# A hybrid encoder layer: the output projection as plain products, the second norm's root moved behind the MLP, MLP operands made in halves

## The chip, the cores and the metric

One core of a Trainium2 chip runs the whole layer in one launch. The metric is the device time of that launch in microseconds (us); lower is better. Engines are named as in the profile: PE (TensorE matmuls), PEld (its weight loads), DVE (VectorE), ACT (ScalarE), POOL (GpSimd), SP (SyncE, which issues most DMAs here).

## The reference, cut to what matters

640 tokens (512 of a prompt, 128 of eight samples), D = 1024. The change lies in the last third of the layer; what comes before (input projection, sparse attention, RWKV-7 mixing) is untouched.

```python
mixed = jax.nn.sigmoid(ga) * z_a + jax.nn.sigmoid(gb) * z_b     # z_a, z_b: the branch projections
x = x + mixed @ p['w_out']                                      # output projection, 1024 x 1024
h2 = rms_norm(x, p['norm2_g'])                                  # root of the mean square per token
x = x + jnp.square(jax.nn.relu(h2 @ p['w_ff1'])) @ p['w_ff2']   # first and second MLP matrix, 1024 x 4096
y = rms_norm(x, norm_f_g)
```

## The kernel before

**Layout.** Arrays lie by channel: 8 tiles of 128 channels on the partitions, 640 tokens along the free axis, in two halves of 320 (`TOKENS`). Weights come in units of 128 x 512. Every matmul is done three times in a rounded float format: high x high, low x high, high x low, where "high" is the rounded operand (made by ACT or POOL) and "low" is the rest, operand minus high (made by DVE or POOL). I call the making of the low part a rest.

**Plain products.** `gemm` (lines 859 to 874) multiplies one unit by 640 tokens: four blocks of 128 rows, three matmul pairs each (384 and 256 columns). The branch stage uses it: per output tile c one unit for the RWKV branch and one for attention. POOL splits each unit into high and low (lines 762 to 770), two units ahead of PE; SP loads four ahead.

**Product groups.** From the output projection on, products are done by a Strassen-Winograd scheme. A group G treats a pair of output tiles by both token halves as a 2x2 product of 512-row blocks: seven products of 512 x 128 by 320 tokens instead of eight. Groups 0 to 3 are the output projection, 4 to 19 the first MLP matrix (`FF1`), 20 to 35 the second (`FF2`, in four quarters of four groups; a quarter is a quarter of the 4096 hidden channels). Each product needs a weight operand (A11, A12, A21, A22 or one of the sums S1 to S4, formed by DVE in `block_sum` and rounded by ACT in `product_high`, five products ahead; rests by POOL, for products 1 and 2 by DVE) and a token operand (B11, B22, B21, or one of the sums T1 to T4, formed by DVE).

**Order.** Each engine has its own loop over G and n (the product), with waits on semaphores: `p_used` counts finished products. What an engine does behind product (G, n) stands in its loop in order, so a waiting instruction holds all behind it. Tables say behind which product an operand of the second matrix is summed (`SUM_AT`), rounded (`HIGH_AT`), and its rest made (`REST_AT` on DVE, `POOL_REST_AT` on POOL). PE waits for a PSUM bank until its last content has been read: three banks in turn within a group, two sets of banks in turn between groups.

**Output projection.** DVE multiplies the branch results by the gates and adds them (`merged`), then forms the T operands of it and their rests (lines 2659 to 2695), and with the block sums of group 0 in between; ACT rounds (`merged_parts`). PE can begin group 0 only after the last tile, product by product. DVE adds the products into x1 (`add_out`). Meanwhile ACT scales pieces of x1 by the norm's weight into `hx`, DVE forms T1 to T4 of it and rests (`h_sum`, `h_rest`, `h_after`).

**First matrix.** The norm's root is not in the operands. ACT squares x1, DVE adds the squares, PE averages them over channels behind group 5, ACT and DVE (`newton`) make `rstd2`. ACT copies products 0, 1, 2 and 6 from PSUM to `hid_raw`, DVE adds 3, 4 and 5 (`add_hidden`). `hidden_scale` (line 2787) then does relu and the factor `rstd2` in one DVE operation per piece, ACT squares. The last quarter's pieces are scaled and squared behind products of groups 25 to 28 (`SCALE_AT`).

**Second matrix.** DVE sums (`hidden_sum`) and makes rests (`hidden_rest`) of 128 x 1280 elements in one instruction each; POOL makes two of seven rests. DVE adds all seven products into x1 (half of which, `x1_late`, was saved to memory in the first matrix and read back in group 21).

**End.** ACT squares the finished tiles, DVE adds the squares, PE averages, ACT and DVE make the root, DVE scales, SP and ACT store.

Of the kernel before, what the change touches and what calls it, by code (L numbers as in the profile page):

```python
# [121 lines left out]
HIGH_AT = ({(19, n): (0, n) for n in range(PRODUCTS)} | {(23, n): (1, n) for n in range(PRODUCTS)}
           | {(25, 0): (2, N_B21), (25, 1): (2, N_B22), (26, 0): (2, N_T3), (27, 0): (2, N_B11), (27, 1): (2, N_T1),
              (27, 2): (2, N_T2), (27, 3): (2, N_T4)}
           | {(29, 0): (3, N_B11), (29, 1): (3, N_B21), (29, 2): (3, N_B22), (29, 4): (3, N_T1), (29, 6): (3, N_T3),
              (30, 4): (3, N_T2), (30, 6): (3, N_T4)})
REST_AT = {(19, 2): (0, N_B11), (19, 3): (0, N_T1), (19, 6): (0, N_T2), (20, 0): (0, N_T3), (20, 1): (0, N_T4),
           (23, 1): (1, N_B11), (23, 3): (1, N_T1), (23, 6): (1, N_T2), (24, 0): (1, N_T3), (24, 1): (1, N_T4),
           (27, 1): (2, N_B11), (27, 3): (2, N_T1), (27, 6): (2, N_T2), (28, 0): (2, N_T3), (28, 1): (2, N_T4),
           (29, 6): (3, N_B11), (30, 6): (3, N_T1), (31, 0): (3, N_T2), (31, 3): (3, N_T3), (31, 6): (3, N_T4)}  # L130
# [2856 lines left out]
```

## Time and profile before

| | before |
|---|---|
| median of 3 runs | 1130.23 us (1128.4 to 1131.87) |
| profiled execution: time | 1129.91 us |
| profiled execution: span, first to last instruction | 1128.1 us |
| busy: PE, PEld | 1053.1 us (93%), 984.8 us (87%) |
| busy: DVE, ACT, POOL | 840.4 us (74%), 515.8 us (46%), 592.1 us (52%) |
| mean granted clock of TensorE | 0.982 of full speed |

A busy share is an average over stages with different limits. What counts is, stage by stage, whether PE works without a gap, and if not, which engine's work ended last before it went on.

### The profile page before, as it was taken

To read this page: it belongs to the slowest core of one execution; us is meant where nothing else is said; L and a number is where in the kernel's file an instruction comes from. 1 tells how busy PE (TensorE), PEld (TensorE's weight loads), DVE (VectorE), ACT (ScalarE), POOL (GpSimd) and SP (SyncE) were. 2 spreads that over 40 slices of the span, in tenths; PEclk is the share of its full clock that TensorE was granted. 3 is DMA by queue.
4 is the path that set the end of the run, shared out by engine and by line. 5 is a ranking of instruction groups with operands and counts; after the bars stand their busy time and mean duration, and the time that the engine had idled before them with its cause. 6 is when DMAs were issued, how large, how long until landed. Compare 5 with 4: busy or idle time off the path is not lost.

```text
span 1128.1 us, 24020 instructions
## 1 busy us (share of the span) xinstructions
PE 1053.1 (93%) x9437; PEld 984.8 (87%) x9445; DVE 840.4 (74%) x1407; ACT 515.8 (46%) x1026; POOL 592.1 (52%) x525
## 2 busy tenths in 40 slices
PE   9999999999999999999997988999999899959895
PEld 7978999988888898888997878899999898859895
DVE  7972778965764986652579798778779878998765
ACT  6343345433334333333413556555656646535353
POOL 7832576743221466332376345445556968565841
PEclk9999999999999999999999899999999999989998
DMA  7443542300002322222332212332232322212222
GB/s 251 105 85 64 95 112 66 121 20 19 25 4 87 108 58 65 76 75 67 133 85 64 76 61 63 134 86 90 76 94 85 119 88 75 76 38 81 70 76 93
DMA packets 48509, 92.04 MB, mean 82 GB/s; under 512 B 6632, under 2 KB 11120, under 8 KB 47952
## 3 DMA queue, kind: packets, MB, share of 16 engines
q1 hardware_dynamic: 43792, 80.50, 23.2%
q10 hardware_dynamic: 4608, 10.04, 4.4%
q8 instruction: 75, 1.23, 0.5%
q14 instruction: 34, 0.28, 0.1%
HBM read 81.37 MB, written 9.15 MB: 80 GB/s over the span
## 4 chain that ended last, share of the span: by engine, by line
PE 68%; DVE 19%; POOL 5%; issue 5%; ACT 2%; DMA 1%; SPq 0%; DVEq 0%; ACTq 0%; POOLq 0%
PE wk L1549 16%; PE acc L1549 14%; PE acc L876 13%; PE acc L877 8%; PE wk L1036 3%; POOL p_lo L846 2%; POOL hid_lo L852 1%; DVE h_lo L2738 1%; DVE score L2306 1%; PE acc L1086 1%; DVE max L2300 1%; DVE invs L2448 1%; PE acc L1111 1%; POOL w_lo L846 1%; DVE xT L2243 1%
## 5 line engine op out<-in xcount | busy, mean ns | idle before, releaser
L766 POOL TENSOR_TENSOR w_hi<-w_raw,ones_w 128x32 fp32r<-128x32 f32 x98 | 36.2, 369 | 214.9 <-PE acc L877 188.7
L769 POOL TENSOR_TENSOR w_lo<-w_raw,w_hi 128x512 fp32r<-128x512 f32 x98 | 142.5, 1454 | 8.2
L846 POOL TENSOR_TENSOR p_lo<-w_raw,p_hi 128x512 fp32r<-128x512 f32 x54 | 79.6, 1474 | 100.9 <-ACT p_hi L2001 100.9
L876 PE MATMUL acc<-h_hi,w_hi 128*128 128x384 f32 x292 | 105.7, 362 | 0.6 <-ACT gt L1898 0.6
L876 PE MATMUL acc<-h_lo,w_hi 128*128 128x384 f32 x292 | 98.7, 338 | 0.0
L876 PE MATMUL acc<-h_hi,w_lo 128*128 128x384 f32 x292 | 98.7, 338 | 0.0
L846 POOL TENSOR_TENSOR w_lo<-w_raw,w_hi 128x512 fp32r<-128x512 f32 x36 | 52.5, 1461 | 65.8 <-ACT w_hi L2001 65.8
L877 PE MATMUL acc<-h_lo,w_hi 128*128 128x256 f32 x292 | 81.5, 279 | 0.0
L877 PE MATMUL acc<-h_hi,w_lo 128*128 128x256 f32 x292 | 81.5, 279 | 0.0
L877 PE MATMUL acc<-h_hi,w_hi 128*128 128x256 f32 x292 | 81.5, 279 | 0.0
L2787 DVE SCALAR_TENSOR_TENSOR hid_raw<-hid_raw,rstd 128x320 f32<-128x320 f32 x64 | 74.9, 1224 | 0.0
L846 POOL TENSOR_TENSOR p_lo<-w_sum,p_hi 128x512 fp32r<-128x512 f32 x43 | 65.7, 1532 | 13.9 <-ACT p_hi L2001 13.7
L767 POOL TENSOR_SCALAR w_hi<-w_raw 128x480 fp32r<-128x480 f32 x98 | 71.7, 732 | 0.1
L876 PEld LDWEIGHTS acc<-h_hi,w_hi 128*128 128x128 f32 x292 | 54.9, 188 | 8.3 <-issue 4.8
L877 PEld LDWEIGHTS acc<-h_hi,w_hi 128*128 128x128 f32 x292 | 55.0, 188 | 0.4
L877 PEld LDWEIGHTS acc<-h_lo,w_hi 128*128 128x128 f32 x292 | 54.9, 188 | 0.0
L877 PEld LDWEIGHTS acc<-h_hi,w_lo 128*128 128x128 f32 x292 | 54.9, 188 | 0.0
L876 PEld LDWEIGHTS acc<-h_hi,w_lo 128*128 128x128 f32 x292 | 54.8, 188 | 0.0
L876 PEld LDWEIGHTS acc<-h_lo,w_hi 128*128 128x128 f32 x292 | 54.8, 188 | 0.0
L846 POOL TENSOR_TENSOR w_lo<-w_sum,w_hi 128x512 fp32r<-128x512 f32 x29 | 48.7, 1681 | 10.8 <-ACT w_hi L2001 10.7
L1549 PE MATMUL acc<-hid_hi,p_hi 128*128 128x320 f32 x132 | 41.8, 317 | 8.8 <-DVE x L2711 4.9
L816 POOL TENSOR_TENSOR merge<-br,e_masks 128x512 f32<-128x512 f32 x19 | 24.0, 1271 | 48.5 <-PE acc L1086 27.6
(552 smaller groups left out, 3704.7 us busy)
## 6 DMA issues: line engine op xcount, KB each, us to landing
w_raw<-w SPq DMA_DIRECT2D x224, 256.0 KB, 2.7
a_even<-w SPq DMA_DIRECT2D x18, 256.0 KB, 3.0
line_scratch<-line ACTq DMA_DIRECT2D x8, 384.0 KB
xT<-xT SPq DMA_DIRECT2D x4, 640.0 KB, 7.0
x<-xT ACTq DMA_DIRECT2D x1, 2560.0 KB, 9.3
bias_p<-line_scratch SPq DMA_DIRECT2D x8, 256.0 KB, 3.9
kc<-k_cache SPq DMA_DIRECT2D x8, 256.0 KB, 2.6
vc<-v_cache SPq DMA_DIRECT2D x8, 256.0 KB, 2.7
```

The source lines that it names most:

```text
L766: nc.gpsimd.tensor_tensor(hi[:, s, 0:LEAD], w_raw[:, r, 0:LEAD], ones_w[:], ALU.mult).then_inc(w_high, 1)
L767: nc.gpsimd.tensor_scalar(hi[:, s, LEAD:], w_raw[:, r, LEAD:], 1.0, 1.0, ALU.mult, ALU.mult).then_inc(w_high, 1)
L769: nc.gpsimd.tensor_tensor(lo[:, s, :], w_raw[:, r, :], hi[:, s, :].bitcast(F32), ALU.subtract).then_inc(w_split, 1)
L816: nc.gpsimd.tensor_tensor(merge[n % 2][:], br[i % 2][:, :, 0, :], over_heads(m, NH), ALU.mult).then_inc(merge_set, 1)
L846: nc.gpsimd.tensor_tensor(lo, factor(G, FACTOR[n]), hi.bitcast(F32), ALU.subtract).then_inc(pool_low, 1)
L852: nc.gpsimd.tensor_tensor(hid_lo[quarter][n][:], hid_raw[quarter][n][:], hid_hi[quarter][n][:].bitcast(F32), ALU.subtract).then_inc(hid_re ...
L876: mm(out[:, 0:CUT], w_, x_[:, k0 + b, 0:CUT], start=go, stop=end)
L877: done = mm(out[:, CUT:T], w_, x_[:, k0 + b, CUT:T], start=go, stop=end)
L1036: return mm(out, lhsT, rhs, start=start, stop=True, skip_group_check=True)
L1086: done = mm(acc[half(c), p, j * HD:(j + 1) * HD], merge[m % 2][half(c), 4 * p + j, :], invs[i % 2][half(c), p, 0, j, :], start=True, stop= ...
L1549: done = mm(bank(G, BANK[n]), w_[:, b * P:(b + 1) * P], x_, start=FIRST[n] and b == 0 and m == 0, stop=b == 3 and m == 2, skip_group_check ...
L2787: V.scalar_tensor_tensor(x, x, 0.0, rstd2[:, TOKENS[half]], ALU.max, ALU.mult).then_inc(hid_scaled, 1)
```

## The change

1. **Output projection plain.** 16 units by `gemm`, in the tile order 0, 4, 1, 5, ... (`OUT_ORDER`), so that a pair of tiles that the first matrix's operands need together is done one after the other. `merged` is no longer summed into T operands: ACT rounds it with the factor 0.5, DVE makes one rest per tile. Groups are renumbered: first matrix 0 to 15, second 16 to 31.
2. **h2 operands in PSUM.** Behind each tile ACT writes the scaled pieces of x1 to free PSUM banks, DVE forms T1 to T4 there with one scalar_tensor_tensor each and makes the rests.
3. **Root on the second matrix's sum.** relu(h r)^2 = r^2 relu(h)^2, so `hidden_scale` goes; ACT does Relu and Square, and the sum over the second matrix, in `ff_out`, is multiplied by the squared `rstd2` and added to x1 at the end (`scale_out` on POOL for two pairs of tiles, `scale_pair` and `form_last` on DVE for the others, `form_pair` for the addition). The first quarter of the second matrix is evicted like the first matrix: four copies by ACT, three additions by DVE.
4. **x1 goes to memory** whole (8 tiles in place of 4) and is read back by SP at the start of group 28 of the new count.
5. **Halves.** Sums and rests of the second matrix's operands, on DVE and POOL, are two instructions of 128 x 640 in place of one of 128 x 1280; the semaphore is raised by the second. The tables have new places.

```diff
-FF1, FF2, END = 4, 20, 36
+OUT_ORDER = [c for b in range(4) for c in (b, b + 4)]
+FF2, ADDS, END = 16, 20, 32
...
+SUM_AT = {(6, 0): (0, N_T1), (6, 6): (0, N_T3), (7, 0): (0, N_T2), (7, 6): (0, N_T4),
+          (17, 0): (1, N_T1), (17, 6): (1, N_T3), (18, 0): (1, N_T2), (18, 6): (1, N_T4),
+          (21, 0): (2, N_T1), (21, 6): (2, N_T3), (22, 0): (2, N_T2), (22, 6): (2, N_T4),
+          (25, 0): (3, N_T1), (25, 6): (3, N_T3), (26, 0): (3, N_T2), (26, 6): (3, N_T4)}
+HIGH_AT = ({(15, n): (0, n) for n in range(PRODUCTS)} | {(19, n): (1, n) for n in range(PRODUCTS)}
+           | {(21, 2): (2, N_B21), (21, 4): (2, N_B22), (22, 2): (2, N_T3), (23, 0): (2, N_B11), (23, 1): (2, N_T1),
+              (23, 2): (2, N_T2), (23, 4): (2, N_T4)}
+           | {(25, 2): (3, N_B21), (25, 4): (3, N_B22), (26, 0): (3, N_T1), (26, 2): (3, N_B11), (26, 4): (3, N_T3),
+              (27, 0): (3, N_T2), (27, 2): (3, N_T4)})
+REST_AT = {(15, 1): (0, N_B11), (15, 3): (0, N_T1), (15, 6): (0, N_T2), (16, 0): (0, N_T3), (16, 2): (0, N_T4),
+           (19, 1): (1, N_B11), (19, 3): (1, N_T1), (19, 6): (1, N_T2), (20, 0): (1, N_T3), (20, 3): (1, N_T4),
+           (22, 3): (2, N_T3), (23, 1): (2, N_B11), (23, 3): (2, N_T1), (23, 6): (2, N_T2), (24, 0): (2, N_T4),
+           (26, 3): (3, N_T1), (27, 0): (3, N_B11), (27, 1): (3, N_T3), (27, 3): (3, N_T2), (27, 6): (3, N_T4)}
+POOL_REST_AT = {(16, 0): (0, N_B21), (16, 4): (0, N_B22), (20, 0): (1, N_B21), (20, 4): (1, N_B22),
+                (23, 4): (2, N_B21), (23, 6): (2, N_B22), (27, 4): (3, N_B21), (27, 6): (3, N_B22)}
...
-                if G == FF1 + 4:
+                if G == 4:
                     sp.wait_ge(sq_ready, 2 * KD)
-                    sp.dma_start(x1_saves, x1[:, 4:, :]).then_inc(x1_in, 16)
-                if G == FF2 + 1:
+                    sp.dma_start(x1_saves, x1[:]).then_inc(x1_in, 16)
+                if G == FF2 + 13:
                     sp.wait_ge(x1_in, 32)
-                    sp.wait_ge(p_used, product(FF2 - 1, 3) + 1)
+                    sp.wait_ge(p_used, product(FF2 + 12, 0))
                     sp.dma_start(x1_late[:], x1_saves).then_inc(x1_in, 16)
                 sp.wait_ge(w_summed, summed(G - 1, S4))
                 sp.wait_ge(pool_low, pool_count(G - 1, 3))
                 load_block(G, A12)
...
+            for pos in range(KD):
+                if pos < 2:
+                    pe.wait_ge(branch_read, 2 * (KD - 2) + pos + 1 + SEED)
+                else:
+                    pe.wait_ge(acc_read, 2 * (pos - 1))
+                for half in range(2):
+                    gemm(U_OUT + 2 * pos + half, tile_acc[pos % 2], half == 0, half == 1, m_hi, m_lo, 4 * half,
+                         each=([op_low], 4 * half) if pos == 0 else None)
...
+            def h_raw(b, n, tile, half):
+
+                x = h_bank(n)
+                do(A(x, x1[:, tile, TOKENS[half]], ACT.Copy, scale=v("g2", tile)))
+                do.settle()
+                high(h2_hi[n][:, b, :], x, op_high)
...
+            def copy_out(G, n):
+
+                if G == 12 and n == 0:
                     act.wait_ge(x1_in, 32)
+                A(out_piece(G, n), bank(G, BANK[n]), ACT.Relu if G < FF2 and n == 6 else ACT.Copy).then_inc(act_read, 1)
+
+            def hidden_square(G, n):
+
+                x = out_piece(G, n)
+                if n == 6:
+                    act.wait_ge(act_read, 4 * G + 4)
+                else:
+                    act.wait_ge(dve_read, 3 * G + n - 2)
+                    do(A(x, x, ACT.Relu))
+                    do.settle()
+                A(x, x, ACT.Square).then_inc(hid_sq, 1)
...
+                if pos % 2 == 0:
+                    add_x1(pos, 0)
+                    dve.wait_ge(acc_read, 2 * pos + 1)
+                    dve.wait_ge(op_high, h_part(b, N_B11))
+                    h_sum(b, N_T1, b, 1, v("g2", b), N_B11, ALU.subtract)
+                    h_rest(b, N_B11)
+                    dve.wait_ge(op_summed, h_sum_count(b, N_T1))
+                    h_rest(b, N_T1)
...
-                V.tensor_tensor(hid_lo[quarter][n][:], hid_raw[quarter][n][:], hid_hi[quarter][n][:].bitcast(F32),
-                                ALU.subtract).then_inc(op_low, 1)
+                for two in (slice(0, 2), slice(2, 4)):
+                    done = V.tensor_tensor(hid_lo[quarter][n][:, two, :], hid_raw[quarter][n][:, two, :],
+                                           hid_hi[quarter][n][:, two, :].bitcast(F32), ALU.subtract)
+                done.then_inc(op_low, 1)
...
+            def form_pair(g):
+
+                x = x1_late[:, 2 * g:2 * g + 2, :]
+                V.tensor_tensor(x, x, ff_out[g // 2][:, 2 * (g % 2):2 * (g % 2) + 2, :], ALU.add).then_inc(y_formed, 1)
...
+            def form_last(n):
+
+                c, cols = (6, 7, 6, 7)[n - 3], TOKENS[n in (4, 5)]
+                dve.wait_ge(out_read, added(END - 1) + n + 1)
+                x, y = out_tile(c)[:, cols], x1_late[:, c, cols]
+                do(V.tensor_tensor(x, x, rstd2[:, cols], ALU.mult))
+                do.settle()
+                V.tensor_tensor(y, y, x, ALU.add).then_inc(y_formed, 1)
...
+                    if G == 2 and n == 0:
+                        dve.wait_ge(rms_root, 2)
+                        newton(rstd2[:], newton2[:], var2[:], 0.0, None)
                         do.settle()
+                        do(V.tensor_tensor(rstd2[:], rstd2[:], rstd2[:], ALU.mult))
...
+                    if FF2 + 12 < G < END - 1 and n == 6:
+                        g = G - FF2 - 13
+                        dve.wait_ge(x1_in, 48)
+                        dve.wait_ge(op_low_p, 8 + g + 1)
+                        form_pair(g)
+                    if G == END - 1 and n == 0:
+                        scale_pair(2)
+                        form_pair(2)
+                    if G == END - 1 and n >= 3:
+                        form_last(n)
```

## Rows read from the trace of the kernel before

**Rows 1.** Stage table: window, length, busy (count) of five engines, granted clock, DMA share, GB/s.

```profile
552.70:609.00 56.30, 55.83 (x378) 55.20 (x377) 45.92 (x56) 12.10 (x25) 39.02 (x44) 1.00 0.38 122
609.00:686.30 77.30, 58.92 (x362) 56.21 (x360) 68.64 (x110) 42.77 (x87) 31.27 (x23) 0.91 0.22 62
735.00:860.00 125.00, 125.00 (x855) 125.00 (x854) 100.05 (x135) 75.02 (x162) 69.15 (x51) 1.00 0.29 86
966.20:1022.46 56.26, 41.95 (x254) 40.75 (x254) 52.08 (x61) 24.54 (x42) 33.07 (x18) 0.88 0.19 60
1022.46:1034.80 12.34, 12.34 (x86) 12.34 (x86) 9.51 (x16) 8.33 (x11) 6.95 (x5) 1.00 0.28 77
```

**Rows 2.** Timeline of PE: start, duration, line, operands; idle before it and what ended it.

```profile
566.67 0.34 PE L876 MATMUL acc<-rw_hi,w_hi 128*128 128x384 f32 x1
...
609.01 0.31 PE L1549 MATMUL acc<-m_hi,p_hi 128*128 128x320 f32 x1
...
621.78 0.64 PE L1549 MATMUL acc<-m_hi,p_hi 128*128 128x320 f32 x1 [9.09 <-DVE x L2708]
```

**Rows 3.** Chain of waits, merged: start, duration, what. One row is one product group.

```profile
724.62 12.31 PE wk L1549 x84
...
860.03 12.31 PE acc L1549 x84
...
901.63 12.32 PE wk L1549 x84
...
953.83 12.39 PE wk L1549 x84
...
1022.46 12.34 PE wk L1549 x84
...
1064.53 12.31 PE acc L1549 x84
...
1101.46 12.32 PE wk L1549 x84
```

**Rows 4.** Line 1549: first matrix's matmuls, shortest/median/longest ns, first and last start.

```profile
L1549 PE MATMUL acc<-h_hi,p_hi x132: 302/309/555, 686.3 to 871.7; 128*128 128x320 f32 x132
```

**Rows 5.** Groups by form, from 621 us: count, busy us, mean ns, idle before.

```profile
L2787 DVE SCALAR_TENSOR_TENSOR hid_raw<-hid_raw,rstd 128x320 f32<-128x320 f32 x64 | 74.9, 1224 | 0.0
L2805 DVE TENSOR_TENSOR hid_lo<-hid_raw,hid_hi 128x1280 fp32r<-128x1280 f32 x20 | 39.6, 1979 | 0.0
L2001 ACT ACTIVATE hid_hi<-hid_raw 128x1280 fp32r<-128x1280 f32 x28 | 35.4, 1264 | 0.7 <-DVE hid_raw L2798 0.7
L2798 DVE TENSOR_TENSOR hid_raw<-hid_raw,hid_raw 128x1280 f32<-128x1280 f32 x16 | 28.2, 1764 | 1.7 <-issue 1.6
L852 POOL TENSOR_TENSOR hid_lo<-hid_raw,hid_hi 128x1280 fp32r<-128x1280 f32 x8 | 27.6, 3452 | 1.6 <-ACT hid_hi L2001 1.6
L846 POOL TENSOR_TENSOR p_lo<-w_raw,p_hi 128x512 fp32r<-128x512 f32 x53 | 77.8, 1469 | 100.9 <-ACT p_hi L2001 100.9
L2114 ACT ACTIVATE hid_raw<-hid_raw 128x320 f32<-128x320 f32 x64 | 26.5, 461 | 2.8 <-DVE hid_raw L2787 2.8
L2106 ACT ACTIVATE hid_raw<-acc 128x320 f32<-128x320 f32 x32 | 13.9, 434 | 15.2 <-PE acc L1549 15.2
```

**Rows 6.** Timeline of DVE: the same operation at its slowest and undisturbed.

```profile
991.79 4.17 DVE L2805 TENSOR_TENSOR hid_lo<-hid_raw,hid_hi 128x1280 fp32r<-128x1280 f32 x1
...
1035.58 1.49 DVE L2805 TENSOR_TENSOR hid_lo<-hid_raw,hid_hi 128x1280 fp32r<-128x1280 f32 x1
```

**Rows 7.** Chain of waits behind the last product: addition, first scaled pieces.

```profile
1113.81 0.50 DVE x_late L2711
...
1117.09 1.56 DVE x L2883 x2
```

**Rows 8.** DMA issues of the page: tensors, queue, count, KB each, us to landing.

```profile
w_raw<-w SPq DMA_DIRECT2D x224, 256.0 KB, 2.7
...
x<-xT ACTq DMA_DIRECT2D x1, 2560.0 KB, 9.3
```

More of the change, by code:

```diff
@@ L122 @@
[L122 to L130, printed above, removed]
@@ L150, in operand_free @@
     return product(FF2 + 8, 0)
-def sum_free(quarter, n):
-    return {0: {N_T1: 0, N_T3: 0, N_T2: product(FF2 - 1, 0) + 1, N_T4: product(FF2 - 1, 1) + 1}[n]}.get(
-        quarter, product(FF2 + 4 * (quarter - 1), 0))
+SUMS = 2 * (KD - 1)
 LEAD = 32
@@ L221, in stream_at @@
         return U_GATE + 6 * c + 5 - k
+    if U_OUT <= u < U_FF:
+        pos, half = divmod(u - U_OUT, 2)
+        return U_OUT + 2 * OUT_ORDER[pos] + half
     return u
@@ L721, in _ @@
                     load_v(d - S_FIRST + 1)
+            for u in range(U_OUT, U_FF):
+                if u == U_FF - RAW:
+                    sp.wait_ge(w_split, u - RAW + 1)
+                    sp.dma_start(a22_even[:], dram["w"][block_row(0, A22)]).then_inc(block_in[A22], 16)
+                load_at(u)
             def load_block(G, r):
@@ L1997, in _ @@
             act.dma_start(x1[:], dram["xT"]).then_inc(x1_in, 16)
+            for c in range(KD):
+                act.wait_ge(merged_set, c + 1)
+                A(m_hi[:, c, :], merged[:], ACT.Copy, scale=0.5).then_inc(op_high, 1)
             def high(dst, src, signal):
@@ L2172, in _ @@
-                    if G > FF2 + 12 and n < 2:
-                        y_done(2 * (G - FF2 - 13) + n)
+                            A(var2[:, TOKENS[half]], bank(half, 2), ACT.Identity, bias=eps_c[:, 0:1]).then_inc(rms_read, 1)
+                        act.wait_ge(rms_read, 3)
+                        A(rstd2[:], var2[:], ACT.Abs_reciprocal_sqrt).then_inc(rms_root, 1)
+                    if G < FF2 and n in (4, 5):
+                        hidden_square(G, n - 1)
+                    if 0 < G <= FF2 and n in (0, 2):
+                        hidden_square(G - 1, 5 if n == 0 else 6)
@@ L2694, in _, with add_x1, h_sum @@
-            block_sum(0, S4)
-            def add_out(G, n):
-                g = G if G < FF1 else (G - FF2) % 4
-                second = n in (1, 4, 6)
-                c = g + 4 * second if G < FF1 else 2 * g + second
-                half = n in (1, 2, 4, 5)
-                if n == 0:
+            def add_x1(pos, half):
+                x = x1[:, OUT_ORDER[pos], TOKENS[half]]
+                V.tensor_tensor(x, x, tile_acc[pos % 2][:, TOKENS[half]], ALU.add).then_inc(acc_read, 1)
+            def h_sum(b, n, tile, half, weight, other, op):
+                V.scalar_tensor_tensor(h_bank(n), x1[:, tile, TOKENS[half]], weight, h_bank(other), ALU.mult, op
+                                       ).then_inc(op_summed, 1)
@@ L2740, in h_after @@
[L2740 to L2770 removed]
+                V.tensor_tensor(x, x, bank(G, BANK[n]), ALU.add).then_inc(out_read, 1)
```

498 lines of the change are left out of this document (195 added, 303 removed).

## The prediction

> **What bounds the kernel now.** Read first the stage table [rows 1]: TensorE (PE) is busy throughout the last 560 us, except in two stretches. From 609.0 to 686.3 it works 58.9 of 77.3 us, from 966.2 to 1022.5 42.0 of 56.3 us. So I price PE's own work first, and then what holds it up.
>
> PE's pace comes from two views. In the branch stage [rows 2] the work of tile 2 starts at 566.67 and the first product after tile 7 at 609.01: 12 weight units in 42.34 us, 3.53 us per plain unit (640 columns). In the chain of waits [rows 3] a group of seven products (84 matmuls of 320 columns) takes 12.31 us wherever PE is not held.
>
> The group starts give the losses [rows 3]. Out projection, groups 0 to 3: from 609.01 to 686.3 [rows 2, 4], 77.3 us for 4 x 12.31 = 49.2: 28.1 lost. There the reader is to see the first matmul at 621.78 after 9.1 us of idleness, taking 0.64 us where the one at 609.01 took 0.31 [rows 2], and VectorE (DVE) busy 68.6 of 77.3 us [rows 1]: it forms the Strassen operands of `merged` and then of h2. The mean granted clock of the stretch is 0.91 [rows 1]; part of it ran at 1.2 instead of 2.4 GHz after the idleness. Groups 4 to 6: 686.3 to 724.62, 38.3 for 36.9: 1.4 lost, at the root. Groups 7 to 18 lose nothing (860.03 starts group 18). Groups 19 and 20, the seam between the two matrices: 872.34 to 901.63: 4.7 lost. Groups 21 to 24: 52.2 for 49.2: 3.0. Groups 25 to 28: 68.6 for 49.2: 19.4. Groups 29 to 31: 42.1 for 36.9: 5.1. Groups 32 to 34 lose nothing. Together 33.6 us in the two matrices. The 19.4 has one owner: DVE, busy 52.1 of 56.3 us [rows 1], does twelve of the `hidden_scale` operations there beside sums and rests. From PE's end (1113.78) to the span's end lie 14.3 us [rows 3, 7].
>
> **Part 1, plain out projection.** Removed: 28 products, their weight sums and roundings, and the Strassen operands of `merged`. Added: 16 plain units, 16 x 3.53 = 56.4 us on PE. What feeds them must be hidden. POOL splits 14 units and rounds twice in the branch stage (44 operations, 39.0 us, [rows 1]): less 2 x 1.5 [rows 5], 2.6 us per unit, under 3.53. DVE has 45.9 of 56.3 us of work there now and loses the forming of four sums per pair; new are one sum, one rounded difference and ACT's rounding per tile. The last tile's difference is needed by unit 1's fourth block, 3.53 + 2.6 = 6.2 us after the branch ends; its chain (product 0.8, sum 0.8, ACT 0.7, difference 0.8, each estimated by the 0.78 of a 128x640 operation [rows 7]) takes about 3.3, up to 5. So no wait there. If that cover were gone, it would cost the 2 us by which the chain overran.
>
> In the new stage DVE does, per pair of tiles (14.1 us of PE), four additions, four sums and seven rests of 320 columns: 15 x 0.5 = 7.5 us by the 0.50 of such an addition from PSUM [rows 7], plus waits for ACT of about 3. It fits. Behind the last unit, group 0's products 0 and 1 have their operands already (they need the pair's first tile only), and cover 3.5 us; product 2's last block is asked for at +4.8, its rest is the seventh DVE step, at about +3.5. No stall, bounds 0 to 3. The four weight sums and five roundings queued ahead of the last tile wait on DVE and ACT for block A12, whose slot comes free with unit 113's split; at 2.7 us per load [rows 8] it lands some 1.5 us before the unit ends, so the additions behind it are not held. Stage: 77.3 to 56.4, **20.9 gained**.
>
> **Part 2, the root on the second matrix's sum.** `hidden_scale` goes: 64 operations, 74.9 us of DVE at 1.22 each [rows 5]. The 1.4 us at the root goes to 1.3 (two statistics products, 0.6, and ACT's squares in groups 0 and 1, 0.7). ACT gains three Relus per group. It now has 75.0 / 125 x 12.31 = 7.4 us per group [rows 1]; three operations at 0.46 (priced like the Square, [rows 5]) make 8.8, and the wait from each Relu to its Square, which no row shows, I bound by 0 and 0.3 and take as 0.1: 9.1 of 12.31. Hidden. If it were not, each microsecond above 12.31 would cost 16. ACT also evicts the first quarter of the second matrix (4 x 0.43 per group), where it has room; DVE's additions there fall from seven to three.
>
> The new danger is the seam, groups 15 and 16 of the new count (used from here on). ACT has 9.1 + 7 x 1.26 (the roundings, [rows 5]) = 17.9 us in 12.3 there, and PE in group 16 waits for ACT's evictions, where it waited for DVE before. ACT ends 5.6 late; of this PE feels what exceeds its head start of one product, 1.8: 3.8. I take **4** (1 to 7), against 4.7 now.
>
> **Part 3, operands in halves.** In groups 21 to 27 DVE's fixed work per group is 9.5 less two sums of 1.76 = 6.0 [rows 1, 5]. Each quarter adds four sums and five rests. A whole one takes 1.49 undisturbed and 4.17 at worst [rows 6], 1.76 and 1.98 on average [rows 5]. Two 640-column ones take 1.56 undisturbed [rows 7], so halving itself costs 0.07; contention, per half unknown, lies between that of a whole one halved (0.2) and a POOL operation of 1.5 [rows 5]; I take 2.0 a pair, the nearest to the averages. A quarter then has 4 x 6.0 + 9 x 2.0 = 42 of 49.2 us: it fits on average, where groups 25 to 28 did not. Locally groups 22, 23 and 26 stand at 6.0 + 3 x 2.0 = 12.0, group 27 with four rests at 14.0. POOL in such a group has five rests of weights at 1.5 and two halved operands at 3.45 [rows 5]: 14.4. I take 2 us for the second quarter's seam (3.0 now), 2 for the third (0 to 5), **4** for the fourth (1 to 8; 5.1 now).
>
> The Trainium skill speaks against halving here: "VectorE: DVE Perf Modes", section on the TRN2 errata, says that an operation from SBUF pays a fixed latency per instruction, which a large tile pays once and small tiles each. By its `(N+151)/0.96` ns, an estimate, two halves would cost 0.16 us more, 36 pairs 5.7 us of DVE in all; the rows above give 0.07 each. Neither changes the sum, since DVE has 7 us of slack per quarter.
>
> **Part 4, traffic.** Saving and reading x1 doubles. The 2.6 MB read of x took 9.3 us [rows 8]; the new read is issued at the start of group 28, ahead of the block A12 for group 29 in SP's queue, which DVE's sum and ACT's rounding ask for 10.6 us later, with DVE's additions queued behind. 9.3 plus that block's own time makes it 1 to 4 us late; **2** taken (0 to 4). The save lies in the first matrix and has 14 us; 0.
>
> **Part 5, the end.** In the last group DVE gains a scaled pair and a formed pair (128x1280, 1.5 each), and a multiplication and an addition behind each of the last four additions. It then has 7 x 0.5 + 3.0 + four additions of squares at 0.8 + two halves at 0.5 + 8 x 0.5 = 14.7 [rows 7], on top of the first product's 1.8 and one POOL operation of 1.3 to wait for: the last formed half comes about 17.8 after the group's start, where the last addition now ends at 12.85 (1114.31 - 1101.46) [rows 3, 7]. **5 lost** (3 to 7). The 13.8 behind it stay.
>
> **Sum**, against the profiled execution (1129.9, of which the span is 1128.1). 609.0 + 56.4 + 32 x 12.31 (393.9) + 1.3 + losses 4 + 2 + 2 + 4 + 2 = 14, gives PE's end at 1074.6; + 14.3 + 5 = 1093.9; + 1.8 outside the span = 1095.7. The median of the runs is 0.3 above the profiled one: **1096**.
>
> **Rivals.** (a) Halves multiply the handovers: each half of DVE meets a POOL operation in progress. The 4.17 speaks for it, the average of 1.98 against. A pair then costs 3.6, 18 pairs in the last two quarters 29 us more, less 14 of slack: 1111. The Trainium skill, "SBUF — State Buffer", section "Who interferes with whom", has the lock behind this: a DVE operation with two SBUF inputs and a POOL operation exclude each other for the whole instruction. The 1.49 and 4.17 of the same shape agree. (b) With `hidden_scale` gone the seams close too, 10 of the 14 vanish: 1086. For it: groups 32 to 34, without loss at a DVE that idles. (c) The out projection doesn't get PE's pace: operands formed in PSUM come late, and group 0 starts after an idleness as at 621.78, at the low clock: 9.1 + some 6 lost: 1111. For it: the long chain between DVE and ACT; against: seven microseconds of room per tile. (d) The other side: ACT becomes the bound of the first matrix. Place: each group's Relu, wait, Square. It holds PE from 12.31 per group, that is when a pair costs 1.07 more than my 1.02, and makes the kernel slower from 1.8 more; at 2 more, ACT has 15.1, and 16 groups lose 2.8 each: 45 us, 1141. Against it: 64 Squares in the same place now hide fully.
>
> **Numbers.** Forecast 0.60 (own range 1088 to 1105), (a) 0.18, (b) 0.12, (c) 0.06, (d) 0.04. The bounds of parts 1 to 5 add to -12 and +17 if all stood at the same end; the own range takes off what that makes unlikely. Range 1085 to 1112 holds forecast, (b) and most of (a) and (c). A measurement of this kernel tells about 0.3% (3.4 us) from no change. Faster 0.92: all but (d) and 0.04 of (a) and (c), where both come together and leave no difference.
>
> **What would show it.** Plain units back to back from 609 to 665 at full clock, and group 0 behind them: part 1. Groups of the first matrix at 12.31 with ACT near 9: part 2; ACT busy all the time there: (d). PE waiting for ACT's evictions in the first group of the second matrix: the seam. Half operations averaging 1.0 on DVE: part 3; near 1.8: (a). DVE waiting at a weight sum late in group 28: part 4. The last formed half 5 us behind PE's end: part 5. A gap above 3 us between the projection and the first matrix would make the prediction wrong.

## The result and the profile after

The changed kernel takes **1118.0 us** (median of 4 runs, 1115.5 to 1118.4) against 1130.2: a ratio of 0.9888, 95% interval 0.9867 to 0.9909. It is faster by some 12 us (1.1%), where 34 were forecast, and it lies 6 us above the range. The profiled execution took 1118.4 us, its span 1116.6.

Stage table of the kernel after, as [rows 1] (window, its length, then busy time and count of PE, its weight loads, DVE, ACT and POOL, granted clock, DMA share, GB/s): the projection; groups 0 to 2; 3 to 14; the seam, 15 and 16; 21 to 24; 25 to 28; the last group with what lies behind it.

```profile
610.30:666.56 56.26, 56.26 (x386) 56.26 (x385) 28.26 (x56) 16.70 (x36) 35.22 (x47) 1.00 0.26 75
666.56:712.34 45.78, 40.70 (x259) 39.24 (x258) 31.76 (x48) 33.72 (x70) 22.59 (x17) 0.96 0.27 81
712.34:860.14 147.80, 147.80 (x1010) 147.74 (x1009) 74.95 (x118) 103.63 (x232) 81.37 (x60) 1.00 0.34 105
860.14:890.67 30.53, 26.68 (x170) 26.16 (x169) 21.11 (x29) 24.62 (x44) 21.60 (x15) 0.94 0.25 72
943.26:999.43 56.17, 51.33 (x338) 49.26 (x337) 53.23 (x72) 27.16 (x41) 40.41 (x25) 1.00 0.27 77
999.43:1058.63 59.20, 52.36 (x339) 50.78 (x337) 52.35 (x71) 26.52 (x39) 40.30 (x25) 0.97 0.37 116
1083.25:1116.60 33.35, 17.12 (x94) 15.03 (x92) 27.78 (x41) 11.95 (x21) 5.85 (x4) 0.80 0.23 79
```

The reader is to see two things. The projection is PE's own work from end to end, and so are groups 3 to 14 (twelve groups, 147.8 us, 12.32 each). In the other stretches PE is idle by turns: in groups 0 to 2 with neither DVE nor ACT busy throughout (31.8 and 33.7 of 45.8 us), in groups 21 to 28 with DVE close to full. Four of those waits, on PE's timeline:

```profile
672.83 0.41 PE L1578 MATMUL acc<-h_hi,p_hi 128*128 128x320 f32 x1 [2.60 <-ACT hid_raw L2096]
...
880.24 0.41 PE L1578 MATMUL acc<-hid_hi,w_hi 128*128 128x320 f32 x1 [3.08 <-ACT ff_out L2096]
...
1037.56 0.42 PE L1578 MATMUL wk<-hid_hi,w_hi 128*128 128x320 f32 x1 [4.05 <-DVE ff_out L2729]
...
1093.44 0.64 PE L1578 MATMUL wk<-hid_hi,p_hi 128*128 128x320 f32 x1 [2.35 <-DVE ff_out L2729]
```

For all kernels below I took the start of each group of seven products from PE's timeline and subtracted 12.31 us, the pace that [rows 3] gave. What is left over, in us, with the whole kernel's ratio to the kernel before. "End" runs from the start of group 31 to the end of the span (26.6 before, [rows 3]). An entry can differ by 1.5 for reasons that the last section tells.

| kernel | ratio | groups 0–7 | 15, 16 | 18–20 | 21–24 | 25–28 | end |
|---|---|---|---|---|---|---|---|
| forecast | 0.970 | 1.3 | 4 | 2 | 2 | 4 + 2 | 31.6 |
| after | 0.9888 | 8.9 | 5.9 | 3.4 | 6.9 | 10.0 | 33.4 |
| whole, both engines | 0.9833 | 8.9 | 3.7 | 3.4 | 4.0 | 6.3 | 32.6 |
| whole on DVE | 0.9837 | 8.8 | 3.9 | 3.5 | 7.2 | 6.6 | 33.0 |
| quarters on DVE | 1.0131 | 8.6 | 7.5 | 8.9 | 18.8 | 19.1 | 33.1 |
| less on POOL | 0.9939 | 7.9 | 13.3 | 9.1 | 3.3 | 8.6 | 33.0 |
| late squares | 0.9853 | 4.9 | 5.9 | 3.3 | 6.9 | 10.0 | 32.6 |
| Relu² on DVE | 0.9862 | 8.2 | 4.7 | 3.3 | 6.9 | 10.0 | 32.6 |
| scaling on POOL | 0.9887 | 7.9 | 5.9 | 3.3 | 6.9 | 10.0 | 33.3 |
| all four | 0.9801 | 4.1 | 4.9 | 4.9 | 4.0 | 6.3 | 33.3 |
| early eviction | 0.9891 | 8.6 | 5.9 | 3.3 | 6.9 | 10.0 | 32.6 |
| first combination | 0.9794 | 4.4 | 5.3 | 3.4 | 4.0 | 6.3 | 32.9 |
| rests later, twice | 0.9772 | 4.4 | 3.7 | 3.4 | 4.5 | 3.5 | 33.6 |
| rests later, once | 0.9759 | 5.9 | 5.2 | 4.9 | 4.0 | 3.5 | 33.7 |

After against the forecast: 7.6 + 1.9 + 1.4 + 4.9 + 4.0 + 1.7 = 21.5 us (the last from unrounded ends, 33.37 less 31.67), and 1.2 by which group 0 starts later (666.6, where 609.0 + 56.4 = 665.4 was forecast). Together 22.7, which is the distance from the forecast's 1095.7 to 1118.4. So the miss has six places, and two of them, the start of the first matrix and the second matrix's operands, carry most of it.

The operands first. Groups of the changed kernel by form, from the projection on; beside [rows 5], where the same work stood in whole instructions:

```profile
L2759 DVE TENSOR_TENSOR hid_lo<-hid_raw,hid_hi 128x640 fp32r<-128x640 f32 x40 | 54.9, 1413 | 5.3 <-ACT hid_hi L2033 5.3
L2750 DVE TENSOR_TENSOR hid_raw<-hid_raw,hid_raw 128x640 f32<-128x640 f32 x32 | 48.4, 1558 | 0.0
L871 POOL TENSOR_TENSOR hid_lo<-hid_raw,hid_hi 128x640 fp32r<-128x640 f32 x16 | 29.4, 1857 | 3.9 <-ACT hid_hi L2033 3.0 <-DVE hid_raw L2750 0.8
```

A pair costs DVE 54.9/20 = 2.7 (rest) or 48.4/16 = 3.0 us (sum), where 1.98 and 1.76 stood before [rows 5] and I took 2.0. DVE's timeline has the pair undisturbed and disturbed; POOL's row says what ran beside the second (start, duration):

```profile
1021.11 1.55 DVE L2759 TENSOR_TENSOR hid_lo<-hid_raw,hid_hi 128x640 fp32r<-128x640 f32 x2
...
1029.60 3.63 DVE L2759 TENSOR_TENSOR hid_lo<-hid_raw,hid_hi 128x640 fp32r<-128x640 f32 x2
```

```profile
1019.92 1.30 POOL L864 TENSOR_TENSOR w_lo<-w_raw,w_hi 128x512 fp32r<-128x512 f32 x1
1026.74 1.84 POOL L864 TENSOR_TENSOR p_lo<-w_raw,p_hi 128x512 fp32r<-128x512 f32 x1 [5.53 <-ACT p_hi L2033]
1028.56 1.86 POOL L864 TENSOR_TENSOR w_lo<-w_sum,w_hi 128x512 fp32r<-128x512 f32 x1
1030.38 4.25 POOL L871 TENSOR_TENSOR hid_lo<-hid_raw,hid_hi 128x640 fp32r<-128x640 f32 x2
```

POOL was idle for 5.53 us from 1021.2 on, when the first of these pairs ran; it was busy throughout the second, which took 2.1 us longer. It is so row by row: of the 72 halves 53 started while a POOL instruction was in progress (with more than 0.12 us to go); each of them ended 0.68 us behind the end of that instruction, and they took 1.71 us on average. The other 19 took 0.81 to 0.83.

Then the start of the first matrix, on ACT's timeline (last figure: idle before, and what ended it):

```profile
671.68 0.77 ACT L2033 ACTIVATE h_hi<-wk 128x320 fp32r<-128x320 f32 x2
672.33 0.45 ACT L2096 ACTIVATE hid_raw<-acc 128x320 f32<-128x320 f32 x1
...
682.03 0.60 ACT L2033 ACTIVATE w_hi<-wk 128x512 fp32r<-128x512 f32 x1 [2.58 <-DVE wk L2658]
682.53 0.73 ACT L2090 ACTIVATE x_sq<-x 128x640 f32<-128x640 f32 x1
...
701.00 1.28 ACT L2159 ACT_TABLE_LOAD   x1
```

Group 0's first product ends 1.76 us behind 666.56, at 668.3, and its eviction (L2096) runs at 672.33: it stands behind the last tile's operands in ACT's order. Product 2 wants that bank, hence PE's 2.60. ACT then waits 2.58 us for a weight sum, which on DVE stands behind an addition of squares, which waits for ACT's square (idle before it 1.60, 1.37, 2.16 us). ACT is busy 33.7 of 45.8 us there, DVE 31.8: each waits for the other. By groups the 8.9 us are 4.4 (group 0, at the low clock for some matmuls behind the 2.60), 2.3 (group 1) and 2.2 (group 2). In group 2 PE waits 1.61 us for an eviction that stands behind the root on ACT, a table load of 1.28 us in it (the last row above).

### The profile page after: what moved, and what is told of

Its sections match the earlier page's. It is cut to its first block, busy times and chain, and to the rows that moved or that the text cites. A ratio compares the mean times of both kernels' runs of the same rounds, so it can differ in the third digit from the quotient of the medians.

```text
span 1116.6 us, 23961 instructions
## 1 busy us (share of the span) xinstructions
PE 1058.7 (95%) x9493; PEld 988.7 (89%) x9493; DVE 759.4 (68%) x1306; ACT 515.3 (46%) x1039; POOL 597.8 (54%) x563
## 4 chain that ended last, share of the span: by engine, by line
PE 66%; DVE 22%; issue 6%; ACT 4%; POOL 1%; DMA 1%; SPq 0%; DVEq 0%; ACTq 0%; POOLq 0%
PE acc L906 13%; PE acc L1578 13%; PE wk L1578 12%; PE acc L907 9%; PE wk L1066 3%; DVE hid_lo L2759 2%; DVE ff_out L2729 2%; PE wk L906 2%; DVE score L2304 1%; PE acc L1116 1%; DVE max L2298 1%; DVE invs L2446 1%; PE wk L907 1%; PE acc L1141 1%; DVE xT L2241 1%
## 5 line engine op out<-in xcount | busy, mean ns | idle before, releaser
L784 POOL TENSOR_TENSOR w_hi<-w_raw,ones_w 128x32 fp32r<-128x32 f32 x114 | 42.5, 373 | 238.9 <-PE acc L907 209.6
L787 POOL TENSOR_TENSOR w_lo<-w_raw,w_hi 128x512 fp32r<-128x512 f32 x114 | 161.9, 1420 | 9.5
L864 POOL TENSOR_TENSOR p_lo<-w_raw,p_hi 128x512 fp32r<-128x512 f32 x48 | 70.3, 1466 | 87.7 <-ACT p_hi L2033 86.0
L785 POOL TENSOR_SCALAR w_hi<-w_raw 128x480 fp32r<-128x480 f32 x114 | 79.0, 693 | 0.1
L864 POOL TENSOR_TENSOR w_lo<-w_raw,w_hi 128x512 fp32r<-128x512 f32 x32 | 44.3, 1385 | 49.8 <-ACT w_hi L2033 49.7
L864 POOL TENSOR_TENSOR p_lo<-w_sum,p_hi 128x512 fp32r<-128x512 f32 x39 | 58.1, 1501 | 7.1 <-ACT p_hi L2033 7.0
L2759 DVE TENSOR_TENSOR hid_lo<-hid_raw,hid_hi 128x640 fp32r<-128x640 f32 x40 | 54.9, 1413 | 5.3 <-ACT hid_hi L2033 5.3
L2750 DVE TENSOR_TENSOR hid_raw<-hid_raw,hid_raw 128x640 f32<-128x640 f32 x32 | 48.4, 1558 | 0.0
L1578 PE MATMUL acc<-hid_hi,p_hi 128*128 128x320 f32 x140 | 44.5, 318 | 2.8 <-DVE ff_out L2729 2.8
```

Of the source, the lines that this page charges most:

```text
L784: nc.gpsimd.tensor_tensor(hi[:, s, 0:LEAD], w_raw[:, r, 0:LEAD], ones_w[:], ALU.mult).then_inc(w_high, 1)
L785: nc.gpsimd.tensor_scalar(hi[:, s, LEAD:], w_raw[:, r, LEAD:], 1.0, 1.0, ALU.mult, ALU.mult).then_inc(w_high, 1)
L787: nc.gpsimd.tensor_tensor(lo[:, s, :], w_raw[:, r, :], hi[:, s, :].bitcast(F32), ALU.subtract).then_inc(w_split, 1)
L864: nc.gpsimd.tensor_tensor(lo, factor(G, FACTOR[n]), hi.bitcast(F32), ALU.subtract).then_inc(pool_low, 1)
L1578: done = mm(bank(G, BANK[n]), w_[:, b * P:(b + 1) * P], x_, start=FIRST[n] and b == 0 and m == 0, stop=b == 3 and m == 2, skip_group_check ...
L2750: done = V.tensor_tensor(dst[:, two, :], x[:, two, :], y[:, two, :], ALU.subtract)
```

## The experiments

T1 is the theory that every DVE instruction with two SBUF inputs meets a POOL instruction in progress, so that the cost goes with the number of instructions. T2 lets the times of the two engines simply add, however they are cut.

**Whole operations, DVE and POOL.** In `operand_sum`, and the same in both `operand_rest`:

```
-                for two in (slice(0, 2), slice(2, 4)):
+                for two in (slice(0, 4),):
```

> The changed kernel with each operand sum and rest of the second matrix made whole again (one 128x1280 instruction in place of two of 128x640), on VectorE and on GpSimd. Theory T1 (handovers): each VectorE instruction with two SBUF inputs meets a GpSimd one in progress and waits for it, so the cost goes with the number of instructions; whole ones average 1.8 to 2.0 us as in the kernel before (1.76 and 1.98) where the pairs average 2.8 to 3.1, the losses of groups 21 to 27 fall from 16.9 to about 6, time 1107 us. Theory T2 (the two engines share one access to SBUF, and their times simply add): cutting makes no difference, the whole ones take about what the pairs take together, time 1116 to 1120.

Measured: 1109.4 us (1106.5 to 1114.1), ratio 0.9833 [0.9802, 0.9863].

```profile
L2759 DVE TENSOR_TENSOR hid_lo<-hid_raw,hid_hi 128x1280 fp32r<-128x1280 f32 x20 | 43.0, 2155 | 6.5 <-ACT hid_hi L2033 6.5
L2750 DVE TENSOR_TENSOR hid_raw<-hid_raw,hid_raw 128x1280 f32<-128x1280 f32 x16 | 28.9, 1818 | 0.0
```

DVE spends 71.9 us on the operands in place of 103.3. The seam and groups 21 to 28 lose 14.1 in place of 22.8: 8.7 less, as much as the medians differ; by the ratios it is 6.2 us. T2 is refuted; T1 holds in direction and in the price of a whole operation (2.2 and 1.8 us against its 1.8 to 2.0). But the losses of groups 21 to 28 fell to 10.3, not to 6, and PE's largest wait now names POOL:

```profile
1029.61 0.61 PE L1578 MATMUL wk<-hid_hi,w_hi 128*128 128x320 f32 x1 [2.94 <-POOL w_lo L864]
```

The single rows show the meeting, here of two rests with POOL:

```profile
1019.49 2.19 DVE L2759 TENSOR_TENSOR hid_lo<-hid_raw,hid_hi 128x1280 fp32r<-128x1280 f32 x1
...
1022.01 2.18 DVE L2759 TENSOR_TENSOR hid_lo<-hid_raw,hid_hi 128x1280 fp32r<-128x1280 f32 x1
```

```profile
1017.82 2.52 POOL L864 TENSOR_TENSOR p_lo<-w_raw,p_hi 128x512 fp32r<-128x512 f32 x1 [2.91 <-ACT p_hi L2033]
1020.30 2.54 POOL L864 TENSOR_TENSOR w_lo<-w_sum,w_hi 128x512 fp32r<-128x512 f32 x1
```

POOL's end at 1020.34 is followed by DVE's at 1021.68, its end at 1022.84 by DVE's at 1024.19: 1.35 us each time. So it is in all 23 of the 36 whole operations that started beside a POOL instruction (2.18 on average); of the other 13, 12 took 1.48 to 1.49, and one that started together with a POOL instruction took 4.33.

**Whole on DVE alone**, POOL's rests stay in halves:

> Halves undone on VectorE alone, GpSimd's operand rests stay in halves. T1: nearly all of the gain of undoing both, since PE waits for VectorE's additions and 18 of the 22 pairs of the last two quarters are VectorE's: 1107 to 1109 us. If it is GpSimd's halves that cost, no more than 2 us: 1116 to 1118. T2: 1116 to 1120.

Measured: 1111.4 us (1108.4 to 1114.7), ratio 0.9837 [0.9808, 0.9865]. By the ratios nearly all of the gain is DVE's halves. By the places it is not: the seam and groups 25 to 28 lose 2.0 and 3.4 us less, but groups 21 to 24 lose 7.2, as with halves (6.9), and 4.0 only when POOL's rests are whole too. The ratios are too coarse to tell the 3 us (their intervals are 0.6% wide).

**Quarters on DVE**, the opposite direction: `for two in (slice(0, 1), slice(1, 2), slice(2, 3), slice(3, 4))` in DVE's two functions.

> VectorE's operand sums and rests of the second matrix in four instructions of 128x320 in place of two of 128x640. T1: each piece meets a GpSimd instruction of its own, a set of four takes 4 x (0.5 + 0.9) = 5.6 us in place of 2.9, 18 sets in the last two quarters cost VectorE 45 us more, PE loses 20 to 35 of it: 1138 to 1153 us. T2: only the smaller instructions' own cost, four at 0.48 to 0.5 (2.0) against two at 0.78 (1.56), 0.4 a set: 1118 to 1124.

Measured: 1145.2 us (1143.7 to 1147.0), ratio 1.0131 [1.0114, 1.0148]: slower than the kernel before.

```profile
L2759 DVE TENSOR_TENSOR hid_lo<-hid_raw,hid_hi 128x320 fp32r<-128x320 f32 x80 | 66.4, 890 | 4.7 <-ACT hid_hi L2033 4.7
L2750 DVE TENSOR_TENSOR hid_raw<-hid_raw,hid_raw 128x320 f32<-128x320 f32 x64 | 66.0, 1091 | 0.0
```

A set of four takes 3.3 (rest) or 4.1 us (sum), less than the 5.6 of my expectation: 132.4 us on operands in place of 103.3, and the kernel takes 27 us more. T2's 0.4 us a set is out. But not each quarter meets a POOL instruction, as T1 had it: 70 of 144 started beside one, ended 0.35 us behind it and took 1.51 on average; the other 74 took 0.48 to 0.49. So an instruction that meets one loses 1.0 us as a quarter, 0.9 as a half and 0.7 as a whole one: the loss does not shrink with the instruction. Meetings grew from 23 to 53 to 70 as the 36 sets were cut, which is why cutting costs. Of its own cutting costs little: an undisturbed set takes 1.49 us whole, 1.55 in halves and 1.69 in quarters.

**Less on POOL.** POOL's eight operand rests are left out; ACT writes zeros there (two operands of seven lack their low part):

```
+                    if (G, n) in POOL_REST_AT:
+                        ...
+                        A(hid_lo[quarter][o][:], hid_raw[quarter][o][:], ACT.Copy, scale=0.0).then_inc(op_low_p, 1)
```

> GpSimd's eight operand rests of the second matrix are left out: ScalarE writes zeros in their place (so two of each seven operands lack their low part), VectorE's halves stay. T1: GpSimd has 4 instructions fewer to meet in the two groups that it shares with VectorE's rests in each quarter, 0.65 us each, 2.6 per quarter: 1112 to 1114 us. T2: the whole 2 x 2.6 to 2.9 us of GpSimd per quarter come free for VectorE, 5 to 6 in each of the last two quarters where PE waits: 1106 to 1109. If GpSimd has nothing to do with it, 1118.

Measured: 1123.5 us, ratio 0.9939 [0.9922, 0.9957]. As a total this says nothing on the question: the zeros came late in ACT's order in groups 16 and 20, and PE waited for them:

```profile
892.02 0.60 PE L1576 MATMUL acc<-hid_hi,p_hi 128*128 128x320 f32 x1 [4.42 <-ACT hid_lo L2168]
```

In groups 21 to 28, where nothing waits for the zeros, the loss is 11.9 in place of 16.9. T1 had 5.2 less, T2 10 to 12. (T1 had 2.6 in each quarter; it is 3.6 in the third and 1.3 in the last.)

**Late squares.** The squares of x1, two a group in groups 2 to 5, the statistic behind group 6:

```
-                    if G == 0 and 1 <= n <= 4:
-                        x1_square(n - 1)
-                    if G == 1 and n < 4:
-                        x1_square(n + 4)
+                    if 2 <= G <= 5 and n in (1, 3):
+                        x1_square(2 * (G - 2) + n // 2)
```

> The changed kernel with the eight squares of x1 (ScalarE), their seven additions (VectorE), the statistic and its root moved from groups 0 to 2 of the first matrix to groups 2 to 7, two squares a group; the save of x1 and the first quarter's sums follow three groups later. Theory Q (queueing: the squares stand in ScalarE's and VectorE's program order between evictions and weight operands, and each pair waits for the other engine): groups 0 to 2 lose 3 in place of 8.9 (the first 2.6 us wait stays, it stands ahead of the squares), time 1112 us. If the cause is that ScalarE simply lacks room in these groups (its busy time), or stands behind the last tile's operands alone, the loss stays at 8 or moves to the later groups: 1117 to 1119.

Measured: 1113.5 us (1113.0 to 1113.7), ratio 0.9853 [0.9837, 0.9870]. Theory Q holds: groups 1 and 2 lose nothing. What did not go is the root's own part: 2.2 us in group 2 before the move, 0.8 and 1.2 in groups 6 and 7 behind it. Hence 4.9 lost and not 3.

**Relu and Square in one DVE instruction** for three of four pieces:

```
+                V.scalar_tensor_tensor(x, x, 0.0, x, ALU.max, ALU.mult).then_inc(merged_set, 1)
```

> The changed kernel with Relu and Square of three of four hidden pieces made by one VectorE instruction, max(x, 0) times x, 128x320, in place of ScalarE's two. It takes 2.8 us per group from ScalarE. If the seam between the matrices (groups 15 and 16, 5.9 us lost) is ScalarE's overload, it falls to 1 to 3; groups 0 to 2 fall from 8.9 to about 6; VectorE has the 1.5 us per group to spare in the first matrix: 1111 to 1113 us. If the seam is the order of the instructions and not their sum, it stays: 1115 to 1118. If VectorE's added instructions hold up weight sums, slower: 1120 or more.

Measured: 1114.8 us (1113.6 to 1115.9), ratio 0.9862 [0.9846, 0.9879]. The seam fell only from 5.9 to 4.7: with ACT relieved, PE waits in the same place for DVE, which has a rest in halves there.

```profile
878.14 0.53 PE L1578 MATMUL acc<-hid_hi,w_hi 128*128 128x320 f32 x1 [2.59 <-DVE hid_lo L2760]
```

So ACT's overload was one of two owners of the seam. With whole operations and Relu on ACT it is 3.7.

**The third pair's scaling on POOL**, in the last group (on DVE `scale_pair(2)` goes, and `form_pair(2)` stands one product later):

```
+                    if G == END - 1 and n == 3:
+                        scale_out(2)
```

> The changed kernel with the scaling of the third pair of output tiles, in the last group, on GpSimd (between its rounding rests) in place of VectorE, and that pair formed one product later. If the 6.7 us that the end got longer are VectorE's row of pair operations in the last group (2.60, 2.17 and 2.47 us, the first two PE waits 0.38 and 2.35): 2 to 3 us less, 1115 to 1116. If the four last halves, each scaled and formed behind its addition, set the end: no change, 1117 to 1119.

Measured: 1117.6 us, ratio 0.9887 [0.9871, 0.9904]: no difference, although DVE lost an operation of 2.17 us. POOL's and DVE's rows show where it went:

```profile
1083.49 4.17 POOL L880 TENSOR_TENSOR ff_out<-ff_out,rstd 128x1280 f32<-128x1280 f32 x1 [0.19 <-DVE ff_out L2731]
```

```profile
1087.69 2.57 DVE L2782 TENSOR_TENSOR x_late<-x_late,ff_out 128x1280 f32<-128x1280 f32 x1 [1.17 <-POOL ff_out L880]
1090.18 1.88 DVE L2770 TENSOR_TENSOR y_sum<-y_sum,y_sq 128x640 f32<-128x640 f32 x1
```

DVE waits 1.17 us for POOL, and POOL's roundings, pushed back, then meet the pair (2.57) and an addition (1.88, undisturbed 0.82).

**All four together:**

> Whole operand operations, late squares, max-times on VectorE and GpSimd's scaling together. If the four causes are separate places that PE waits at in turn, their gains add: 9 + 6 + 5 + 2.5 under 1118, 1095 to 1098 us. If one hides behind another (VectorE's added instructions against its operand sums, or the same waits counted twice), 1100 to 1106.

Measured: 1107.6 us (1105.7 to 1109.3), ratio 0.9801 [0.9784, 0.9817]. The gains don't add: the seam is 4.9, and PE waits 2.86 us there for a rest of DVE, among whose instructions the max-times now stand.

**Early eviction.** ACT evicts group 0's first product ahead of three h2 operands; DVE forms the fourth weight sum behind its first additions:

```
                     h_sum(b, N_T2)
+                    if b == 3:
+                        act.wait_ge(p_used, 1)
+                        copy_out(0, 0)
+                        product_high(0, 4)
                     h_sum(b, N_T3)
```

> The changed kernel, with the first eviction of group 0 (ScalarE) moved ahead of the last three h2 operands of the projection's last tile, one rounding of weights and the fourth weight sum behind them. If the 2.6 us that PE waits in group 0 stem from ScalarE's order (the eviction stands 4 us behind the operands), the wait falls to 0 to 0.8, with it the slow matmuls after it: 2.5 to 4 us less, 1114 to 1115.5. If the operands themselves come late, or the wait moves to the next product, whose operands are now later, no change: 1117 to 1119.

Measured: 1116.9 us, ratio 0.9891 [0.9868, 0.9914]: no difference. The wait moved two products on. Product 4 uses the same bank and wants product 2's eviction, which now stands behind the later operands:

```profile
676.34 0.41 PE L1578 MATMUL acc<-h_hi,w_hi 128*128 128x320 f32 x1 [1.81 <-ACT hid_raw L2052]
```

**First combination:** whole operations, late squares, early eviction, and in the last group the third pair scaled on POOL and formed two products later than in the run with its scaling on POOL alone (`form_pair(2)` at n == 3).

> Whole operand operations, late squares and the early eviction, and in the last group the third pair scaled on GpSimd and formed two products later than on VectorE before. Relu and Square stay on ScalarE. If the places are independent: 8.7 (whole) + 4.6 (squares) + 2.5 (eviction) + 1 (end) under 1118: 1101. If the start of the first matrix is bounded by VectorE and ScalarE together whatever their order, 1104 to 1106.

Measured: 1105.9 us (1105.6 to 1106.2), ratio 0.9794 [0.9773, 0.9816]. The early eviction and the end gave next to nothing again; the other two add.

**POOL's rests later,** in both last quarters, on top of that:

```
-                (23, 4): (2, N_B21), (23, 6): (2, N_B22), (27, 4): (3, N_B21), (27, 6): (3, N_B22)}
+                (23, 6): (2, N_B21), (24, 4): (2, N_B22), (27, 6): (3, N_B21), (28, 4): (3, N_B22)}
```

> The kernel of the run before, with GpSimd's two operand rests of the third and fourth quarters two to five products later (one of each in the first group that uses them). With whole operations PE waits in groups 23 and 27 (4.0 and 6.3 us lost) for VectorE and for GpSimd's roundings behind these rests. If that is where they stand, 2 to 5 us less than the run before. If VectorE and GpSimd together have too much work in these groups, wherever the two rests stand, the loss moves to groups 24 and 28: within 1 us of the run before.

Measured: 1102.0 us (1099.6 to 1108.0), ratio 0.9772 [0.9732, 0.9812]. Groups 25 to 28 lose 3.5 in place of 6.3, groups 21 to 24 4.5 in place of 4.0: in the third quarter the loss only moved, from 4.0 in group 23 and 0.1 in group 24 to 2.2 and 2.3. The same for the last quarter alone:

> The kernel with whole operations, late squares, early eviction and the later forming at the end, with GpSimd's two operand rests moved later in the fourth quarter alone (one behind the last rounding for group 27, one in group 28); in the third quarter they stand as in the changed kernel. If the gain of moving both quarters' rests (1105.9 to 1102.0) came from group 27, where VectorE has four rests and GpSimd had two beside its roundings, this keeps it: group 27 loses 3.5 in place of 6.3, 1102 to 1103.5. If it came from the third quarter, or is the scatter between runs, 1105 to 1106.

Measured: 1105.2 us (1101.2 to 1108.2, 5 runs), ratio 0.9759 [0.9742, 0.9775]. The place is confirmed, group 27, by its loss of 3.5; the median lies where the expectation's other branch had it, and the total is not told apart from the two runs before. Both versions beat the changed kernel by 1.2 to 1.3% and the one before by 2.3 to 2.4%.

## Why the prediction was wrong, step by step

**Part 1 was right on the projection, wrong on what stands behind it.** PE runs the 16 plain units back to back from 610.24 to 666.56: 56.3 us (forecast 56.4), group 0 directly behind them, clock 1.00. The 21 us are there. "No stall, bounds 0 to 3" failed: I followed the operands of product 2, and PE waits 2.6 us there for a PSUM bank, whose eviction ACT has behind the last tile's operands. With the matmuls at the low clock behind it group 0 loses 4.4. That the place of this one eviction is the whole cause is refuted by the early eviction: the row of operands of the last tile, which DVE and ACT make by turns, is late as a whole, and PE meets it at one product or another. The four weight sums ahead of that tile's operands took 0.68, 1.80, 1.57 and 0.69 us; I had held them for harmless. What they cost by themselves was not measured, so why the row is late stays open.

**Part 2 failed at the squares.** I set the root's part at 1.3 us from the length of ACT's squares. ACT's average was right (103.63/147.8 x 12.31 = 8.6 us per group, forecast 9.1). But in the first groups the order counts: a square, its addition on DVE, a weight sum behind that, ACT's rounding behind the sum. Groups 1 and 2 lose 4.5. With squares and root moved they lose nothing, and groups 6 and 7 lose 2.1 at the root; moving took 4.0 us away by the ratios (4.0 in the profile too, but 1.5 of that is the clock of group 0, see the last section).

**The seam** was 5.9, forecast 4, within its bounds (1 to 7). ACT's overload was the right owner but not the only one: with whole operations it is 3.7, and with ACT relieved DVE took its place. Of these 2.2 us 0.7 is wait (PE waits 3.08 us in group 16 with halves, 2.41 with whole operations) and the rest the clock behind it: in the first combination a wait of 2.40 in the same place is followed by matmuls at 1.2 GHz, and the seam is 5.3.

**Part 3 failed at the pair's price.** "I take 2.0 a pair" was the mis-sized term; 2.7 and 3.0 were measured. A half averages 1.4 and 1.6, between the 1.0 that would have shown the forecast and the 1.8 of rival (a); of the bounds on the wait per half (0.2 and 1.5), 0.6 to 0.7 came true on average, 0.9 for a half that met a POOL instruction and 0 for the others. Rival (a) named the mechanism: a half meets a POOL operation in progress. I gave it 0.18, since I read the average of 1.98 [rows 5] as the price of the work, when it was a mixture: of the 36 sums and rests of the kernel before, 22 met a POOL instruction and took 2.14, 14 met none and took 1.48. The Trainium skill, "SBUF — State Buffer", section "Who interferes with whom", says that a DVE instruction with two SBUF inputs and a POOL instruction that reads SBUF exclude each other. The three cuts (whole, halves, quarters) agree, with the 1.35, 0.68 and 0.35 us that lie between POOL's end and DVE's at each meeting, and its rule was the one to weigh more. By the formula of the other page of the Trainium skill that I cited, "VectorE: DVE Perf Modes", section on the TRN2 errata, halving costs 0.16 us a pair, an estimate. Undisturbed it is 0.06 (1.55 against 1.49), and neither is what halving costs here.

Halves explain 8.7 of the miss, 1.5 of it by the clock in the seam. For the rest in groups 21 to 28 (10.3 lost even with whole operations, forecast 6) the place in the last quarter is shown: taking a POOL rest out of group 27 brought 2.8 there. A reason stood in my own sum, 14.0 us on DVE and 14.4 on POOL in group 27, which I held against 12.3 each; where they exclude each other, their SBUF work has to fit together. That this is the cause is argued, not shown: the same move in the third quarter gained nothing.

**Part 4 was wrong, by 2 us:** no wait at a weight sum in group 28; the read of x1 landed within 11.0 us and nothing waited for it. Group 28 did lose 1.5, but PE waits there for an addition on DVE (1.21 us at 1049.73), and with whole operations it loses 0.1.

```profile
x_late<-x_scratch SPq DMA_DIRECT2D x1, 2560.0 KB, 11.0
```

**Part 5** was 6.7, forecast 5, inside 3 to 7. The last formed half comes 19.7 us behind the start of group 31 (17.8 forecast). DVE's pairs there, against 1.5 each in the sum:

```profile
1084.26 2.60 DVE L2780 TENSOR_TENSOR x_late<-x_late,ff_out 128x1280 f32<-128x1280 f32 x1
...
1087.18 2.17 DVE L2786 TENSOR_TENSOR ff_out<-ff_out,rstd 128x1280 f32<-128x1280 f32 x1
1089.39 2.47 DVE L2780 TENSOR_TENSOR x_late<-x_late,ff_out 128x1280 f32<-128x1280 f32 x1
```

2.7 us more in all. The end lies between 32.6 and 33.7 in all kernels, whether anything was changed there or not: in the run that took an operation from DVE, it came back as waits.

**The rivals:** (a) came true in part 3, though at 8.7 us and not at 15: not every half met a POOL instruction, and a pair took 2.7 to 3.0 us and not 3.6. By itself it would still have been inside the range. (c) came in small: the projection kept PE's pace and group 0 began at once, but the chain between DVE and ACT on the last tile, with the low clock behind it, cost 4.4 us where (c) had 15. The queue of squares in groups 1 and 2 was in no rival. (b) and (d) did not come.

## What to carry to other kernels

An engine's average duration of an operation beside another engine can mix undisturbed instructions with ones that waited for an instruction of the other in progress. The wait is about as long as what is left of the other's instruction, however short one's own is, so cutting an operation adds chances to wait: price the pieces by the undisturbed row, plus such a wait for the share of them that will meet one (here 53 of 72 halves, 0.9 us each). Where two engines exclude each other, also compare the sum of their times with the length of the tightest group before calling either hidden; here this is an argument, which one quarter bore out and the other did not. And where two engines feed each other in program order, go through the order of the first groups instruction by instruction; a busy share of three quarters did not show the loss here.
